# A hybrid retention and convolution layer: convolution ahead of the prefix state, rows modulated as rows and turned by DMA

## The diff under test

The order of the stages becomes: modulation, convolution, first merge, prefix keys and state, retention. Only the first four main tiles and the last prefix tile (for the convolution's two tokens of halo) are still turned by TensorE. All other tiles stay rows: VectorE multiplies by 1/rms and a row of gains, GpSimd adds a row of shifts, and the sync queue turns the bf16 rows by DMA, main tiles into X, prefix tiles into two slots of the weight ring. The prefix rows thereby carry scale and shift, and the state needs no bias sum. The first merge goes by token blocks, not by channels, so that the prefix rows can take the place of Y's blocks one by one. Modulation columns come from products with two columns, straight as columns; the two rows for the first norm are formed besides by wide products.

```diff
-        chunks = [adak(1, 0), adak(1, 1), adak(0, 0), adak(0, 1), wchunk(w_in, 0, 512)]
+        chunks = [ada(1, 0), ada(1, 1), ada(0, 0), ada(0, 1)]
+        conv_chunks = [[wchunk(w_in, 0, c + jg * 512) for c in (4096, 5120, 3072)] for jg in range(2)]
+        mod_chunks = [ada(v, n) for v in (2, 4, 3, 5) for n in range(2)]
+        chunks += conv_chunks[0] + mod_chunks[0:3] + conv_chunks[1] + mod_chunks[3:8]
+        chunks += [wchunk(w_co, 0, 0), wchunk(w_in, 0, 7168), wchunk(w_co, 0, 512), wchunk(w_in, 0, 7168 + 512)]
+        chunks += [None, wchunk(w_in, 0, 512), None, wchunk(w_in, 0, 1024), wchunk(w_in, 0, 1536), wchunk(w_in, 0, 0)]
...
+                w.wait_ge(wl[slot_of[4]], landed[4])
+                sp.dma_start(out=scr[7][:, :], in_=brow1_d).then_inc(d_row, 16)
+                sp.dma_start(out=scr[8][:, :], in_=nrow_d).then_inc(d_row, 16)
+                sp.dma_start(out=G_t[:, :], in_=brow0_d).then_inc(d_row, 16)
+                w.wait_ge(wl[slot_of[5]], landed[5])
+                for i in range(5, 9):
                     x_load(i)
+                w.wait_ge(wl[slot_of[6]], landed[6])
+                for i in range(9, 13):
                     x_load(i)
...
+                for t in range(4, 16):
+                    if t >= 8 and t < 12:
+                        w.wait_ge(s_ua, t - 7)
+                        x_load(t + 5)
+                    w.wait_ge(s_ua, t - 3)
+                    sp.dma_start_transpose(out=X[:, :, t * 128:(t + 1) * 128], in_=u_row(t)).then_inc(mt[t // 4 - 1], 16)
...
+                def p_turn(g):
+                    for t in range(4 * g, 4 * g + 4):
+                        w.wait_ge(s_ua, 12 + t + 1)
+                        for h in range(2):
+                            sp.dma_start_transpose(out=u_cols[g % 2][:, 4 * h:4 * h + 4, t % 4 * 128:(t % 4 + 1) * 128],
+                                                   in_=p_row(t)[:, h, :]).then_inc(pt[g % 2], 16)
...
+                def col_mm(s, b, c0):
+                    for a in range(4):
+                        for k in R8:
+                            i = mm(pa[b][:, c0 + 2 * a:c0 + 2 * a + 2], s[:, k, a * 128:(a + 1) * 128], crep[:, k, 0:2], k)
+                    i.then_inc(s_md, 1)
...
+                for u in range(32):
+                    tb, j = u // 8, u % 8
+                    jg, jj = j // 4, j % 4
...
+                def p_k(t):
+                    s = use(C_WK)
+                    w.wait_ge(pt[t // 4 % 2], 128 * (t // 8 + 1))
+                    if t < 2:
+                        w.wait_ge(s_m1, 31)
+                    else:
+                        w.wait_ge(s_rot, 2 * (t - 2) + 2)
                     for k in R8:
+                        i = mm(pa[t % 2], u_cols[t // 4 % 2][:, k, t % 4 * 128:(t % 4 + 1) * 128], s[:, k, :], k)
+                    i.then_inc(s_pk, 1)
...
+                for t in range(16):
+                    p_k(t)
+                    if t == 3:
+                        w.wait_ge(s_m1, 32)
+                    if t >= 3:
+                        for k in range(6):
+                            p_m(t - 3, k, 2 + k)
+                for k in range(6):
+                    for t in range(13, 16):
+                        p_m(t, k, 2 + k)
...
                 r_qk(0)
+                for k, b, sm in ((6, 2, s_meA), (7, 3, s_meD)):
+                    w.wait_ge(sm, 1)
+                    for t in range(16):
+                        p_m(t, k, b)
                 r_v(0, 0)
                 r_v(0, 1)
...
+                            dve.scalar_tensor_tensor(out=x_buf(i), in0=x_buf(i), scalar=r, in1=g_row, op0=ALU.mult, op1=ALU.mult).then_inc(s_sc, 1)
...
+                        pool.tensor_tensor(out=out, in0=a, in1=b, op=ALU.add).then_inc(s_ua, 1)
```

More of the change, by code:

```diff
@@ L168, in build_program @@
             slot_of.append(slot_of[RELEASED[i - NSLOT]])
-        landed = [16 * (slot_of[:i].count(slot_of[i]) + 1) for i in range(len(chunks))]
+        landed = [16 * (sum(slot_of[j] == slot_of[i] and chunks[j] is not None for j in range(i)) + 1) for i in range(len(chunks))]
+        u_cols = [ring[slot_of[c]] for c in C_U]
         wl = [sem("w_landed%d" % i) for i in range(NSLOT)]
[L173 to L176, removed]
+        d_ct, d_pos, d_bn = sem("d_ct"), sem("d_pos"), sem("d_small")
+        d_dec, d_pm, d_gnw, d_fnw = sem("d_dec"), sem("d_posp"), sem("d_gnw"), sem("d_fnw")
+        xl = [sem("x_landed%d" % i) for i in range(6)]
         s_csil, s_init, s_crep = sem("csil_done"), sem("init_done"), sem("crep_done")
+        d_row, d_mask = sem("d_rows"), sem("d_mask")
         s_tab, s_sin = sem("tab_step"), sem("sin_done")
         s_sq, s_vr, s_rs, s_sc = sem("x_squared"), sem("x_var"), sem("x_rstd"), sem("x_scaled")
+        s_rc, s_ua = sem("mod_row_copied"), sem("u_row_added")
         s_md, s_vm = sem("mod_mm"), sem("mod_vec")
[L181 to L184, removed]
+        s_pT, s_paT, s_pvT = sem("x0_transposed"), sem("u0_act"), sem("u0_dve")
+        mt = [sem("main_turned%d" % i) for i in range(3)]
+        pt = [sem("pre_turned%d" % i) for i in range(2)]
+        s_pk, s_rot, s_ps, s_kd, s_uth = sem("pre_k_mm"), sem("pre_rot"), sem("pre_sum"), sem("pre_kd"), sem("halo_and_rows")
+        s_pM, s_meA, s_meD = sem("pre_m_mm"), sem("m_act"), sem("m_dve")
         s_hl, s_za, s_zb = sem("halo_mm"), sem("halo_a"), sem("halo_z")
@@ L233, in f2b_at @@
             return p + 1 if p < 7 else 11 if p == 7 else p + 4 if p < 16 else 23
-        x_extra = {24: "G", 25: 5, 26: "state", 27: "cos", 28: "G", 29: 5, 30: "sin", 31: 6}
+        XM = [(0, 1), (2, 3), (4,)] + [(i, i + 1) for i in range(5, 33, 2)]
+        pre_stage = ((AR[:, 2048:3072], AR[:, 3072:4096]), (scr[1][:, :], scr[2][:, :]))
         def x_buf(i):
[L239 to L242, removed]
@@ L262, in build_program @@
[L262 to L269, removed]
@@ L272, in build_program @@
[L272 to L277, removed]
+            if i < 5:
+                return scr[i][:, :]
@@ new lines, in x_buf, with xs0, u_row @@
+            if i < 17:
+                return Z[:, (i - 5) % 8, :].bitcast(F32)
+            t = i - 17
+            return pre_stage[t // 2 % 2][t % 2]
+        def x_src(i):
+            if i < 17:
+                src, t = (x_main, i) if i < 4 else (x_pre, 15) if i == 4 else (x_main, i - 1)
+            else:
+                src, t = x_pre, i - 17
+            return src[t * 128:(t + 1) * 128, :]
+        def xs0(i):
+            return Y[:, i // 2, (i % 2) * 1024:(i % 2 + 1) * 1024]
+        def u_row(t):
+            return Y[:, 4 + (t % 8) // 2, (t % 2) * 1024:(t % 2 + 1) * 1024]
@@ new lines, in p_row @@
+        def p_row(t):
+            return Y[:, 2 * (t % 4):2 * (t % 4) + 2, (t // 4) * 512:(t // 4 + 1) * 512]
+        g_row, sh_row = scr[5][:, :], scr[6][:, :]
+        junk2 = (AR[:, 0:512].bitcast(BF16), AR[:, 512:1024].bitcast(BF16))
+        junk3 = (scr[4][:, 0:512].bitcast(BF16), scr[4][:, 512:1024].bitcast(BF16))
+        cosP = scr[7][:, :].rearrange("p (t i) -> p t i", i=64)
+        sinP = scr[8][:, :].rearrange("p (t i) -> p t i", i=64)
+        kd = [b.bitcast(BF16)[:, i * 512:(i + 1) * 512] for b in (G_t[:, :], scr[0][:, :], AR[:, 2048:3072], AR[:, 3072:4096]) for i in range(4)]
@@ L384, in sp_program @@
+                for i in range(5):
                     x_load(i)
[L385 to L393, removed]
+                w.wait_ge(wl[slot_of[4]], landed[4])
+                sp.dma_start(out=scr[7][:, :], in_=brow1_d).then_inc(d_row, 16)
@@ new lines, in sp_program @@
+                w.wait_ge(s_tab, 16)
+                w.wait_ge(s_sin, 2)
+                x_load(17)
+                x_load(18)
+                w.wait_ge(s_tab, 32)
+                w.wait_ge(s_sin, 4)
+                x_load(19)
+                x_load(20)
+                for k in range(2, 8):
+                    w.wait_ge(s_ua, 12 + 2 * (k - 2) + 2)
+                    x_load(17 + 2 * k)
+                    x_load(18 + 2 * k)
+                    if k == 3:
+                        w.wait_ge(*freed[11])
+                        p_turn(0)
@@ L422, in sp_program @@
+                w.wait_ge(*freed[18])
+                p_turn(1)
+                w.wait_ge(s_pk, 4)
+                p_turn(2)
+                w.wait_ge(s_pk, 8)
+                p_turn(3)
+                w.wait_ge(s_pM, 8)
+                sp.dma_start(out=mask, in_=mask_d).then_inc(d_mask, 16)
                 w.wait_ge(s_si, 2)
@@ L623, in mod_mm @@
                     i.then_inc(s_md, 1)
+                w.wait_ge(s_crep, 8)
+                for n in range(2):
+                    s = use(n)
+                    col_mm(s, 2, 8 * n)
+                    row_mm0(s, n)
+                w.wait_ge(d_bn, 80)
+                for kp in range(4):
+                    for kk in range(2):
+                        for ti in range(4):
+                            w.wait_ge(s_sc, ti + 1)
```

(136 more changed lines are left out.)

643 lines of the change are left out of this document (197 added, 446 removed).

## The computation

```python
mod = silu(c) @ w_ada + b_ada                       # sh1, sc1, g1, sh2, sc2, g2
u = rmsnorm(h, norm1_w) * (1 + sc1) + sh1
q, k, v, og, cb, cc, cx, ga, gb = split(u @ w_in)   # 8192 columns
ret = groupnorm(retention(rotary(q), rotary(k) * 128**-0.5, v))   # chunks of 64, state from earlier ones
y_ret = (silu(og) * ret) @ w_ret_out
y_conv = (cb * causal_conv3(cc * cx, conv_w)) @ w_conv_out
merged = sigmoid(ga) * y_ret + sigmoid(gb) * y_conv
h = h + g1 * (merged @ w_o)
u2 = rmsnorm(h, norm2_w) * (1 + sc2) + sh2
h = h + g2 * (square(relu(u2 @ w_ff1)) @ w_ff2)
return rmsnorm(h, final_norm_w)
```

## Where the time went without the edit

| | before |
|---|---|
| time, median of 3 | 1276.42 us (1276.14 to 1277.1) |
| profiled execution: time | 1275.71 us |
| its span, slowest core | 1274.2 us (cores 1270.2 to 1274.2) |
| TensorE busy | 1208.2 us, 95% |
| VectorE / ScalarE / GpSimd busy | 517.5 / 412.4 / 484.9 us |
| granted TensorE clock, 8 cores | 0.982 to 0.990 |
| DMA | 131.12 MB in packets, mean 103 GB/s |

### Profiler output for the unedited kernel

One profiled execution on the slowest core, in us unless ns is written; L12 is line 12 of the kernel. 1 busy time (PEld: TensorE's weight loads), 2 busy tenths in 40 slices (PEclk: granted clock), 3 DMA queues, 4 the chain that ended last, 5 costly groups with the idle time before them and its releaser, 6 DMA issues.

```text
span 1274.2 us, 18108 instructions; the slowest of 8 cores (1270.2 to 1274.2 us)
## 1 busy us (share of the span) xinstructions
PE 1208.2 (95%) x6112; PEld 570.3 (45%) x6112; DVE 517.5 (41%) x966; ACT 412.4 (32%) x715; POOL 484.9 (38%) x501
## 2 busy tenths in 40 slices
PE   2589999999999999999999999999999999999997
PEld 0244544444344455554444444444444444444444
DVE  5556567776322267877116333511001450000145
ACT  2364543222111147667422222334410123330012
POOL 1368000100100069898553222366720237662021
PEclk9879999999999999999999999999999999999999
DMA  9949900965834231114932334999555559746233
GB/s 171 204 136 220 170 6 1 132 90 77 115 51 67 36 57 26 34 27 63 161 96 71 116 108 103 168 196 172 81 89 77 132 127 186 119 70 96 42 100 125
DMA packets 118348, 131.12 MB, mean 103 GB/s; under 512 B 36848, under 2 KB 101360, under 8 KB 118256
## 3 DMA queue, kind: packets, MB, share of 16 engines
q0 software_dynamic: 67632, 70.26, 39.4%
q1 hardware_dynamic: 48320, 51.56, 15.5%
q10 hardware_dynamic: 2304, 8.13, 1.6%
HBM read 175.54 MB, written 16.78 MB: 151 GB/s over the span
## 4 chain that ended last, share of the span: by engine, by line
PE 87%; DMA 4%; DVE 3%; POOL 2%; issue 2%; ACT 1%; DVEq 0%; SPq 0%; POOLq 0%; ACTq 0%
PE PS L507 83%; DMA ring<-w_in 3%; DMA X<-x_pre 1%; PE PS L806 1%; PE PS L795 1%; PE PS L807 1%; PE PS L576 0%; POOL Z L1734 0%; POOL ring L1710 0%; POOL scr L1721 0%; POOL rstd L1715 0%; PE PS L771 0%; PE PS L782 0%; PE PS L768 0%; ACT Y L995 0%
## 5 line engine op out<-in xcount | busy, mean ns | idle before, releaser
L507 PE MATMUL PS<-X,ring 128*128 128x512 bf16 x2560 | 566.4, 379 | 4.7 <-ACT scr L1139 4.2
L507 PEld LDWEIGHTS PS<-X,ring 128*128 128x128 bf16 x2560 | 249.8, 98 | 304.9 <-issue 7.2
L507 PE MATMUL PS<-ring,Z 128*128 128x512 bf16 (+1 forms) x912 | 205.5, 381 | 5.1 <-ACT Z L998 3.5
L507 PEld LDWEIGHTS PS<-ring,Z 128*128 128x128 bf16 x912 | 89.8, 99 | 112.0 <-issue 13.3
L507 PE MATMUL PS<-Y,ring 128*128 128x512 bf16 x512 | 121.4, 382 | 5.1 <-DVE Y L1464 2.8
L1235 ACT ACTIVATE scr<-PS 128x512 f32<-128x512 f32 x128 | 76.1, 596 | 136.1 <-PE PS L507 123.7
L507 PE MATMUL PS<-ring,X 128*128 128x512 bf16 x512 | 117.8, 379 | 0.2
L507 PE MATMUL PS<-ring,Y 128*128 128x512 bf16 (+1 forms) x528 | 113.7, 373 | 0.0
L1662 DVE TENSOR_TENSOR AR<-PS,G_t 128x512 f32<-128x512 f32 x16 | 11.1, 691 | 249.8 <-PE PS L507 249.8
L1860 POOL TENSOR_TENSOR Y<-scr 128x512 bf16<-128x512 f32 x64 | 66.5, 1043 | 37.0 <-ACT scr L1235 32.5
L1860 POOL TENSOR_TENSOR Z<-scr 128x512 bf16<-128x512 f32 x64 | 67.1, 1052 | 34.4 <-ACT scr L1235 34.1
(11 more groups left out here) (182 smaller groups left out, 1290.6 us busy)
## 6 DMA issues: line engine op xcount, KB each, us to landing
ring<-w_ff POOLq DMA_DIRECT2D x32, 1024.0 KB, 15.1
ring<-w_in POOLq DMA_DIRECT2D x17, 1024.0 KB, 21.4
ring<-w_ada POOLq DMA_DIRECT2D x12, 1024.0 KB, 13.0
scr<-x_main SPq DMA_DIRECT2D x23, 512.0 KB, 12.1
scr<-h1s SPq DMA_DIRECT2D x32, 256.0 KB, 4.1
y<-scr ACTq DMA_DIRECT2D x15, 512.0 KB, 4.5
h1s<-scr SPq DMA_DIRECT2D x12, 512.0 KB, 6.0
scr<-x_pre SPq DMA_DIRECT2D x8, 512.0 KB, 13.4
```

What stands on the lines that cost most here:

```text
L507: return pe.matmul(out, lhsT, rhs, start=k == 0, stop=k == last)
```

## Timing with the edit

Run time went up by 4.9%.

| | before | changed |
|---|---|---|
| time, median | 1276.34 us | 1339.59 us (1336.63 to 1340.34) |
| ratio to before, 95% interval | 1 | 1.049 (1.0472 to 1.0508) |
| span, slowest core | 1274.2 us | 1338.8 us |
| TensorE busy | 1208.2 us, 95% | 1202.9 us, 90% |
| VectorE / GpSimd busy | 517.5 / 484.9 us | 566.6 / 544.1 us |

What follows compares the result with a forecast made beforehand. TensorE, 95% busy, was taken as the bound: 58 + 1137 - 6 - 7 + 56 = 1238 us, new stops and low clock to about 1261 us span, 1262 us time. Range: 1247 to 1276 us, 8 times in 10.

Steps and rivals of the forecast that it cites:

- Step 1: Convolution start: six weight chunks needed, not five; one more than the fifth at 46.9 us makes about 58 us.
- Step 2: Convolution: the rows on VectorE and GpSimd stay within the pace of 5.3 us of a convolution step.
- Step 3: Second token block: rows must land, be squared, scaled, shifted and turned within the first's 21 us; stop of 8 us.
- the other side: Turning by DMA stands in line with weights and x, kernel takes about 1288 us; slower was given 0.11.
- the six late groups: Three main blocks and three prefix groups, each 6 to 8 us late; some 35 us less the 8 counted.
- Step 4: After the convolution: start and end of the prefix loop 5 us, state product 2 us, no stop listed for the merge.
- Step 5: Low granted clock at the new start: 6 us, after about 8 us lost in 60 to 100 us before.
- 16 allowed for: Convolution losses in the forecast: third convolution chunk 2 us, second token block 8 us, low clock 6 us.

Runs made afterwards that it cites:

- the last run: Changed kernel with row adds on VectorE, six weight loads later, first row pair ahead of convolution step 0, first four chunks in 4 KB runs: 1295.13 us, ratio 1.0151.

## Looking back

### Why the prediction was wrong

The prediction was 1262 us, faster by 1.1%. The kernel took 1339.6 us, slower by 4.9%.

**The main cause.** Ahead of the retention loop TensorE waits for rows that the change sends through VectorE, GpSimd and the DMA queues one after the other, and each of the three was held up by something beside it: VectorE by GpSimd's adds, the turning of rows by weight chunks, GpSimd by its own weight loads. With GpSimd's adds moved to VectorE the kernel took 1318.9 us. With six weight loads also moved back, three of them behind the turning of the second block and three behind the last main rows, it took 1303.2 us. With the first row pair also ahead of the first convolution step, and the first chunks in longer runs, it took 1295.1 us. These are 44 of the 63 us lost. The rest was not taken away by a run. By the trace of the last one it is of the same kind: 8.9 and 8.7 us at two block borders beside weight chunks, 9.9 us in the prefix for turned rows.

**What was right.** TensorE's work got less: its busy time fell by 5 us, with some 15 us of slower clock in it. A modulation chunk formed as columns, by 32 products with two columns, took 0.81 us where one formed by 8 wide products takes 1.73. From the retention loop on nothing changed: 62.7 of the 64.6 us between the spans lie ahead of it.

**Step 1, the start of the convolution: about 58 us was forecast, 70.2 measured.** I added one chunk at the pace of the earlier ones. But the weight queue does not finish its chunks one after the other. In the kernel before, which queued five chunks at the start, 5.24 MB had moved at 46.6 us, which is just the five. In the changed kernel six were queued at once and a seventh from 28.2 us on. At 57.9 us, when the fifth chunk landed, 6.35 MB had moved, so 1.1 MB belonged to chunks behind it. By this, a chunk that is already queued makes the one ahead later. This is read from the two traces and was not isolated by a run. The length of the runs in memory is not the reason: with the first four chunks in runs of 4 KB, as in the kernel before, the fifth still landed at 55.3 us. It is 12 us of the miss on the slowest core. Over the eight cores the convolution began at 62.7 to 70.2 us.

**Step 2, "the rows on VectorE and GpSimd stay within the pace of 5.3 us of a convolution step": this failed, and it is the main step.** I added busy times engine by engine. A step with a row pair needs some 6 us of VectorE, already more than that pace. It took about 10 us, because VectorE stood while GpSimd added: a copy of two columns took 2.32 us for 0.17, a filter tap 2.92 for 0.75, a scaling in the first merge 3.3 for 1.28. With the adds on VectorE all of them were back at 0.17, 0.75 and 1.28 us. The first merge then ran at its full pace, 110.5 us for 122.8, and the prefix took 87.3 us for 97.4. The adds' own time on GpSimd, 2.8 us each, came on top. With the adds left out altogether, so that the rows lack their shift, the kernel took 1298.4 us, 20 us less than with the adds on VectorE.

The Trainium skill's page "SBUF — State Buffer", section "SBUF: two separate sides", says that VectorE and GpSimd share one port pair, which is an exclusive lock for a whole instruction, and that a VectorE instruction in a two-port mode needs it, and one with two SBUF inputs needs it against a GpSimd instruction that reads SBUF. The trace agrees: the filter tap and the scaling have two inputs in SBUF, and each time they stood, 6 taps and 14 scalings, they ended 0.55 and 1.08 us after an add had ended, a little less than the 0.75 and 1.28 us that they need by themselves. The copy has one input, in SBUF, and stood too, 6 times, to 0.03 us after the end of an add; which mode it ran in, no run here shows. Who starts first goes ahead: a scaling that began 0.2 us before an add kept its 1.28 us, and the add took 3.27 us for 2.3. Instructions with one input in PSUM took 0.67 to 0.69 us throughout, but only one of them, a merge product of 0.69 us, ran wholly beside an add, so that they are free of the stop rests on one instance.

**Step 3, 8 us for the second block.** The stop there was 14.0 us, and at the third block 5.0, with 8.2 and 2.4 us behind it for VectorE. The forecast had named the way it ends on the other side, turns in line with weights, at 1288 us, and gave it too little weight. It is confirmed in part. Of the six late groups that it feared three came, with stops of 14.0, 5.0 and 7.2 us. A turn is short, 3.9 us from the start of its issue to its landing with no weights about. It took 19.6 us when GpSimd had issued three weight chunks just ahead. A part of that is the issuing: the sync queue spent 9.9 us on the last two turns of the block, and 2.6 us where the weights came later. With those loads behind the turn, and three more moved back, the stop at the second block fell from 22.0 to 6.0 us and the kernel was 16 us faster. That the DMA turns is not the point: with plain copies in place of the turns the kernel took 1338.5 us. The 8.2 and 2.4 us came from GpSimd's order: it sat 18.8 us in two loads while VectorE needed a 1/rms from it. With these loads moved back, and nothing else changed, the kernel took 1328.6 us.

The Trainium skill's page "DMA: Bandwidth & Descriptors", section "Queues, rings and completion order", says that a DMA engine takes the queues for which it has work in turn, a packet at a time. By that rule a turn shares every engine with the weights and does not wait for all of them. The traces agree. The turn of 19.6 us landed at 122.6 us, while the last of the three chunks, issued 3.6 us ahead of it, landed at 124.8. In the changed kernel a turn issued at 107.77 us took 7.8 us, and the chunk issued at 107.64 us took 14.6.

**Step 4, no loss in the first merge, 5 us in the prefix loop and 2 at the state product.** The merge lost 12.3 us, and the prefix 28 us on top of 69 us of work. VectorE began the first rotation at 433.5 us, some 10 us after its projection, behind a row pair that was late for two reasons: ScalarE had waited 6.1 us for its rows to land, and then its scaling stood against GpSimd (6.55 us for 2.5). The third projection waited 10.4 us for the rotation, and the first decay took 6.33 us for 0.69. With the adds on VectorE the wait for the rotation was 1.8 us. One stop stays in every run, 7 to 11 us on the slowest core at the ninth prefix tile, for turned rows. It was not taken apart.

**Step 5, 6 us for the clock.** The granted clock was 0.70, 0.79 and 0.74 in the three stretches from 60 to 180 us, where TensorE was busy 23 to 26 of 40 us. In the convolution alone this cost about 15 us (52 lost, less 37.2 of stops). It goes with the stops: in the last run, with 25.7 us of stops in the convolution, the same stretches had 0.76, 0.91 and 0.87, and about 8 us went to the clock. Their length alone does not set it: with the adds on VectorE the stops were fewer and longer, 49.5 us, and about 10 us went to the clock.

The ledger: 12 us at the start, 36 in the convolution (52 lost, 16 allowed for), 12 in the merge, 21 in the prefix, together 81. The forecast span of 1261 and 81 make 1342, where 1338.8 were measured.

### What to carry to other kernels

Before work is moved to GpSimd, look at what VectorE does in the same stretch: if its instructions work from SBUF to SBUF, add GpSimd's instruction times to VectorE's, and don't count the two as parallel. Before TensorE's transposes are replaced by DMA, look at what the weight queue issues just ahead of each turn, and place those loads by a semaphore where no turn follows soon. Here a wait behind one turn took away 16 us of stop and brought part of it back at the next two blocks. A stage that was moved to the front of a program has no stage before it to hide its input chain. Its first blocks are to be summed as a chain (land, square, 1/rms, scale, add, turn), not as busy shares.

### What the runs showed of the hardware that was not expected

- A VectorE instruction of 0.17 us, a copy of two columns from SBUF to SBUF, can take 2.32 us beside a GpSimd add of 128 x 1024. The add is slowed too: 2.3 us at the fastest, up to 3.3 us.
- A turning DMA of 128 x 1024 bf16 took 3.9 us from its issue to its landing with no weight chunk on its way, and 7.8 to 20.6 us beside one to three. Its issue alone, 1.2 us otherwise, took the sync queue 8.5 us there (at 110.2 us in the last run).
- Within one execution the cores can differ by 24 us (1267.9 to 1292.3 us in the last run), and 16 of these lie at two waits for turned rows (none and 2.8 us on the fastest core, 8.7 and 9.9 on the slowest).
- Weight chunks of one queue land later the more are queued behind them: the fifth at 46.6 us with none behind, at 57.9 us with two, when 1.1 MB more than the five had moved.
